# The last expert group's down projection, expert by expert in column strips, with the scatter in row strips

**Profiler page.** The page is one execution under the profiler, slowest core; times in us unless marked ns, Lnnn a source line. Parts: engine busy times, 40 slices in busy tenths (PEclk is TensorE's granted clock), DMA queues, the critical chain, the costliest instruction groups (busy, mean ns, idle before and its releaser), DMA issues.

```text
span 1054.6 us, 19386 instructions
## 1 busy us (share of the span) xinstructions
PE 996.8 (95%) x8552; PEld 921.9 (87%) x8552; DVE 627.1 (59%) x831; ACT 514.5 (49%) x693; POOL 19.6 (2%) x23
## 2 busy tenths in 40 slices
PE   7999999999999999999996677799999999999998
PEld 6999999899989999997673455499999999999998
DVE  6798789868766875443110110189985755555566
ACT  5576497844675563532110111277566653443453
POOL 0000021001000000000000000000000000000000
PEclk9999999999999999998998988899999999999999
DMA  7665453446245458688999999955323255555531
GB/s 288 240 240 190 170 200 126 171 155 231 78 162 199 155 205 314 234 358 362 421 419 421 420 421 421 401 196 182 133 81 130 103 218 199 200 176 190 194 121 41
DMA packets 34871, 241.74 MB, mean 229 GB/s; under 512 B 4064, under 2 KB 4448, under 8 KB 6368
## 3 DMA queue, kind: packets, MB, share of 16 engines
q1 hardware_dynamic: 33264, 233.32, 58.2%
q0 software_dynamic: 1232, 6.99, 1.8%
q10 hardware_dynamic: 288, 0.15, 0.1%
HBM read 239.36 MB, written 1.08 MB: 228 GB/s over the span
## 4 chain that ended last, share of the span: by engine, by line
PE 77%; DMA 11%; DVE 7%; ACT 2%; SPq 2%; issue 1%; DVEq 0%
PE ps L473 18%; PE ps L475 18%; PE ps L474 18%; DMA raw<-in_c_weights 6%; PE ps L562 4%; PE ps L1263 3%; DMA wr<-in_c_weights 3%; DMA T8b<-in_c_weights 3%; SPq L3030 2%; DVE wlo L2026 1%; PE ps L1222 1%; PE ps L951 1%; DVE xs L2252 1%; PE ps L1290 1%; PE ps L846 1%
## 5 line engine op out<-in xcount | busy, mean ns | idle before, releaser
L2026 DVE TENSOR_TENSOR wlo<-raw,whi 128x2048 fp32r<-128x2048 f32 (+1 forms) x119 | 271.2, 2282 | 111.8 <-ACT whi L1374 111.4
L473 PE MATMUL ps<-XUh,whi 128*128 128x256 f32 x992 | 280.6, 283 | 0.0
L474 PE MATMUL ps<-XUl,whi 128*128 128x256 f32 x992 | 276.5, 279 | 0.0
L475 PE MATMUL ps<-XUh,wlo 128*128 128x256 f32 x992 | 276.5, 279 | 0.0
L1374 ACT ACTIVATE whi<-raw 128x2048 fp32r<-128x2048 f32 (+1 forms) x119 | 225.0, 1893 | 48.9 <-PE ps L475 40.0
L474 PEld LDWEIGHTS ps<-XUl,whi 128*128 128x128 f32 x992 | 188.1, 190 | 0.7 <-issue 0.5
L473 PEld LDWEIGHTS ps<-XUh,whi 128*128 128x128 f32 x992 | 186.5, 188 | 1.9 <-issue 1.7
L475 PEld LDWEIGHTS ps<-XUh,wlo 128*128 128x128 f32 x992 | 186.4, 188 | 0.0
L1263 PE MATMUL ps<-wr,Xg 128*32 128x256 f32 x432 | 52.3, 449 | 24.8 <-DMA raw<-in_c_weights 10.4
L1263 PEld LDWEIGHTS ps<-wr,Xg 128*32 128x32 f32 x432 | 27.1, 129 | 37.7 <-issue 35.7
L2953 DVE SCALAR_TENSOR_TENSOR sphs<-sphs,wsl,ps 128x256 f32<-128x256 f32 x8 | 3.8, 481 | 90.5 <-ACT sphs L1991 72.1
(11 more groups left out here) (623 smaller groups left out, 2358.3 us busy)
## 6 DMA issues: line engine op xcount, KB each, us to landing
raw<-in_c_weights SPq DMA_DIRECT2D x137, 1024.0 KB, 4.9
wr<-in_c_weights SPq DMA_DIRECT2D x38, 1024.0 KB, 26.4
xhi<-in_c_weights SPq DMA_DIRECT2D x12, 1024.0 KB, 25.5
xlo<-in_c_weights SPq DMA_DIRECT2D x12, 1024.0 KB, 26.4
extra<-in_c_weights SPq DMA_DIRECT2D x10, 1024.0 KB, 27.5
acb<-sums POOLq DMA_DIRECT2D x4, 1024.0 KB, 5.1
T<-in_c_weights SPq DMA_DIRECT2D x4, 1024.0 KB, 24.4
T8b<-in_c_weights SPq DMA_DIRECT2D x4, 1024.0 KB, 25.6
```

The costliest lines, as they stand in the source:

```text
L473: pe.matmul(ps, h(k), xh(k), start=start and k == 0, stop=False, skip_group_check=loose)
L474: pe.matmul(ps, h(k), xl(k), start=False, stop=False, skip_group_check=loose)
L475: t = pe.matmul(ps, l(k), xh(k), start=False, stop=stop and k == kt - 1, skip_group_check=loose)
L2026: dve.tensor_tensor(l[:, 0:n], r, h[:, 0:n].bitcast(F32), ALU.subtract).then_inc(*did("w_lo", "split", i))
```

**Timings so far.**

| | us |
|---|---|
| median of 3 runs | 1048.99 (1046.64 to 1057.67) |
| the profiled execution | 1056.46 |
| its span, first to last instruction | 1054.6 |
| PE busy in the span | 996.8 (95%) |
| DVE busy | 627.1 (59%) |
| ACT busy | 514.5 (49%) |

**Computes.**

```python
def hierarchical_moe(h, ...):              # 32 experts, two of them chosen for each token
    ...
    combine = jnp.sum(one_hot(expert_id, 32) * w_top[..., None], axis=1)
    hg = jnp.einsum('td,edf->tef', t, w_gate)      # d = 1024, f = 256
    hu = jnp.einsum('td,edf->tef', t, w_up)
    act = jax.nn.silu(hg) * hu * combine[:, :, None]
    y = jnp.einsum('tef,efd->td', act, w_down)
h = h + hierarchical_moe(rms_norm(h, norm_moe), ...)
return rms_norm(h, norm_final)             # goes on into the second block
```

**Modification.** For the last group only, the four experts are done one after the other. Down of one expert e: its 1024 columns are four quarters q of 256, and quarter q goes to column strip q, so that the 32 slots of the expert stand four times, in partitions 32q to 32q+31 of one bank (2 or 3, by turns), each time with another quarter of the columns. The result is copied to `Yq[:, e, :]` (128 x 256), by ACT for experts 0 and 2 and by DVE for 1 and 3. Then the scatter of that expert: strip q, 32 rows, is multiplied with `PTq` in row strip q and added into bank 4 + q. `PTq` has for each of the four experts a table in which the 32 slots stand in all four row strips; DVE makes it with eight instructions while it would wait for the last gate, from new constants in `c_slots`. Adding to H goes tile by tile, once the last expert is in; ACT makes the first four tiles of `XP` ahead of the rounding of `hz`'s second piece and the other four behind it.

```diff
+    strips = 128 * 7 + 32 * np.arange(8)[None, :] + p[:, None] % 32
...
+    PTq, Yq = sb("PTq", [128, 4, 256], F32, xu_at), sb("Yq", [128, 4, 256], F32, xu_at + 8 * KB)
...                                                   (pe_last)
-        dps = [tbank.take("down", f, among=(2 + f,))[0] for f in range(2)]
         w.wait_ge(*at_("emptied", "turn"))
-        for e in range(28, 32):
-            w.wait_ge(*at_("loaded", expert["down", e]))
-        for f in range(2):
+        w.wait_ge(*at_("last", "pt"))
+        for e in range(4):
+            i = expert["down", 28 + e]
+            w.wait_ge(*at_("loaded", i))
             for k in range(2):
-                for e in range(4):
-                    o = 32 * e
-                    i = expert["down", 28 + e]
-                    t = pe.matmul(dps[f][o:o + 32, :], aT[:, k, o:o + 32], plain_of(i)[:, k, 512 * f:512 * f + 512], start=k == 0, stop=k == 1)
-                    ...
-        w.wait_ge(*at_("last", "pt"))
-        for d in range(8):
-            w.wait_ge(*at_("emptied", "down", d // 4))
-            ps = psum[4 + d // 2][:, 256 * (d % 2):256 * (d % 2) + 256]
-            t = pe.matmul(ps, Y[:, 128 * d:128 * d + 128], PT[:, :], start=False, stop=True, skip_group_check=True)
-            ...
+                for q in range(4):
+                    o = 32 * q
+                    t = pe.matmul(psum[2 + e % 2][o:o + 32, 0:256], aT[:, k, 32 * e:32 * e + 32], plain_of(i)[:, k, 256 * q:256 * q + 256],
+                                  start=k == 0, stop=k == 1)
+            t.then_inc(*did("w_used", "used", i))
+            w.wait_ge(*at_("last", "quarters", e))
+            for h in range(2):
+                for q in range(4):
+                    o = 32 * q
+                    t = pe.matmul(psum[4 + q][:, 256 * h:256 * h + 256], Yq[o:o + 32, e, 128 * h:128 * h + 128], PTq[o:o + 32, e, :],
+                                  start=False, stop=e == 3, skip_group_check=True)
+                    if e == 3 and h == 1:
+                        t.then_inc(*did(f"last_y{q}", "last", "y", q))
...                                                   (act_program)
-        w.wait_ge(*at_("last", "down"))
-        copy(Y[:, 0:512], tbank.ps("down", 0)[:, :]).then_inc(*tbank.emptied("down", 0))
+        for e in (0, 2):
+            w.wait_ge(*at_("used", expert["down", 28 + e]))
+            copy(Yq[:, e, :], psum[2 + e % 2][:, 0:256]).then_inc(*did("quarters_act", "last", "quarters", e))
...
-        ahead(first["hz"] + 1, end)
-        for c in range(4):
-            w.wait_ge(*at_("moe", "added", c))
-            gained("n_pre2", H, final_pre, c)
+        for k in range(8):
+            if k == 4:
+                ahead(first["hz"] + 1, end)
+            w.wait_ge(*at_("moe", "added", k))
+            copy(XP[:, k, :], H[:, k, :], scale=final_pre[:, k:k + 1]).then_inc(*did("norm_act", "n_pre2", "x", k))
...                                                   (dve_program)
-        w.wait_ge(*at_("used", expert["down", 31]))
-        dve.tensor_copy(Y[:, 512:1024], tbank.ps("down", 1)[:, :]).then_inc(*tbank.emptied("down", 1))
-        for j in range(4):
-            ...
+        for e in (1, 3):
+            w.wait_ge(*at_("used", expert["down", 28 + e]))
+            dve.tensor_copy(Yq[:, e, :], psum[2 + e % 2][:, 0:256]).then_inc(*did("quarters_dve", "last", "quarters", e))
+        for k in range(8):
+            w.wait_ge(*at_("last", "y", k // 2))
+            dve.tensor_tensor(H[:, k, :], H[:, k, :], psum[4 + k // 2][:, 256 * (k % 2):256 * (k % 2) + 256], ALU.add).then_inc(
+                *did("joined", "moe", "added", k))
...                                                   (dve_sparse)
+            if g == 7:
+                w.wait_ge(*at_("gx", 7, 1))
+                for e in range(4):
+                    dve.tensor_scalar(PTq[:, e, :], posrow[:, 0, :], sid[:, 8 + e:9 + e], None, ALU.is_equal).then_inc(*did("moe_dve"))
+                w.wait_ge(*now("moe_dve"))
+                for e in range(4):
+                    t = dve.scalar_tensor_tensor(out=PTq[:, e, :], in0=posrow[:, 1, :], scalar=sid[:, 8 + e:9 + e], in1=PTq[:, e, :],
+                                                 op0=ALU.is_equal, op1=ALU.add)
+                t.then_inc(*did("last_dve", "last", "pt"))
             w.wait_ge(*at_("moe", "silu", g))
...
                 t.then_inc(*did("last_dve", "last", "shs"))
+                return
```

More of the change, by code:

```diff
@@ L145, in constants @@
     reset = np.tile((np.arange(1024) % 64 != 0).astype(np.float32)[None, :], (128, 1))
+    strips = 128 * 7 + 32 * np.arange(8)[None, :] + p[:, None] % 32
     slots = np.concatenate([np.tile(np.arange(128, dtype=np.float32)[None, :], (128, 1)),
-                            (128 * np.arange(16)[None, :] + p[:, None]).astype(np.float32)], axis=1)
+                            (128 * np.arange(8)[None, :] + p[:, None]).astype(np.float32), strips.astype(np.float32)], axis=1)
     return {"c_slots": slots, "c_mat": cst, "c_masks": masks.reshape(128, 7 * 128).astype(np.uint8), "c_reset": reset}
@@ L1340, in pe_last @@
         t.then_inc(*did("last_pe", "last", "turn"))
-        dps = [tbank.take("down", f, among=(2 + f,))[0] for f in range(2)]
         w.wait_ge(*at_("emptied", "turn"))
-        for e in range(28, 32):
-            w.wait_ge(*at_("loaded", expert["down", e]))
-        for f in range(2):
+        w.wait_ge(*at_("last", "pt"))
+        for e in range(4):
+            i = expert["down", 28 + e]
+            w.wait_ge(*at_("loaded", i))
             for k in range(2):
-                for e in range(4):
-                    o = 32 * e
-                    i = expert["down", 28 + e]
-                    t = pe.matmul(dps[f][o:o + 32, :], aT[:, k, o:o + 32], plain_of(i)[:, k, 512 * f:512 * f + 512], start=k == 0, stop=k == 1)
[L1351 to L1354, removed]
-        w.wait_ge(*at_("last", "pt"))
-        for d in range(8):
-            w.wait_ge(*at_("emptied", "down", d // 4))
-            ps = psum[4 + d // 2][:, 256 * (d % 2):256 * (d % 2) + 256]
-            t = pe.matmul(ps, Y[:, 128 * d:128 * d + 128], PT[:, :], start=False, stop=True, skip_group_check=True)
-            if d % 2:
-                t.then_inc(*did("last_pe", "last", "y", d // 2))
+                for q in range(4):
[11 more added lines that the diff above has]
+                        t.then_inc(*did(f"last_y{q}", "last", "y", q))
     def act_program(act):
@@ L2615, in dve_program @@
         w.done = held_
-        w.wait_ge(*at_("used", expert["down", 31]))
-        dve.tensor_copy(Y[:, 512:1024], tbank.ps("down", 1)[:, :]).then_inc(*tbank.emptied("down", 1))
-        for j in range(4):
-            w.wait_ge(*at_("last", "y", j))
-            dve.tensor_tensor(H[:, 2 * j:2 * j + 2, :], H[:, 2 * j:2 * j + 2, :], halves(psum[4 + j]), ALU.add).then_inc(
-                *did("joined", "moe", "added", j))
+        for e in (1, 3):
[5 more added lines that the diff above has]
+                *did("joined", "moe", "added", k))
         state["split"] = moe1
@@ L2630, in dve_program @@
             f = slice(4 * i, 4 * i + 4)
-            for c in (2 * i, 2 * i + 1):
-                w.wait_ge(*at_("moe", "added", c))
+            for k in range(4 * i, 4 * i + 4):
+                w.wait_ge(*at_("moe", "added", k))
             dve.tensor_tensor(T8[:, f, :], H[:, f, :], H[:, f, :], ALU.mult).then_inc(*did("norm_dve", "n_final", "sq"))
@@ L2931, in dve_dense @@
         dve.memset(Xg[:, :, :], 0.0).then_inc(*did("dense_dve", "dense", "xg"))
+        dve.memset(PTq[:, :, :], 0.0).then_inc(*did("last_dve", "last", "pt"))
         dve.memset(shs[:, :], 0.0).then_inc(*did("last_dve", "last", "shs"))
-        dve.memset(PT[:, :], 0.0).then_inc(*did("last_dve", "last", "pt"))
     def dve_sparse(dve, w):
@@ L2966, in dve_sparse @@
                                          op0=ALU.is_equal, op1=ALU.add)
-            if g == 7:
-                t.then_inc(*did("last_dve", "last", "pt"))
-                return
             t.then_inc(*did("moe_dve", "moe", "pt", g))
@@ L3015, in pool_program @@
         pool.dma_start(slots[:, :], I["c_slots"]).then_inc(*did("slots", "dma", "slots", by=16))
-        w.wait_ge(*at_("moe", "added", 3))
+        w.wait_ge(*at_("moe", "added", 7))
         pool.dma_start(masks[:, :], I["c_masks"]).then_inc(*did("reset", by=16))
```

**Effect.** The kernel now needs 0.59% more time.

The changed kernel takes 1060.74 us at the median of 13 runs, against 1053.41 for the kernel before in the same session: a ratio of 1.0059 with an interval of 1.0033 to 1.0086, which on 1050 us is 6.2 us (3.5 to 9.0); the two medians by themselves lie 7.3 apart. One execution of 1427.92 us, far off all others, is left out of the comparison. Both medians lie above the 1048.99 that the prediction started from, so 1060.74 is inside its range of 1050 to 1062 but above its 1055.2; the difference between the two kernels is what it can be held to. The profiled execution took 1059.69 us with a span of 1057.9.

What follows compares the result with a forecast made beforehand. PE, with 77% of the span, was taken as the bound. Start -0.7, waits and exposed adds +5.0, hq's wlo +1.9 sum to +6.2 us: 1055.2 from a median of 1048.99, range 1050 to 1062.

Steps and rivals of the forecast that it cites:

- The start: Ahead of the first down: expert 28 can begin once aT is ready, without waiting for the fourth weight; gain 0.66 us.
- The rival on the early start: Not slower: early aT lets experts 28 to 30 finish before the last weight lands; at best 1047.4 us; chance 0.09.
- The waits behind the copies: Down and scatter: in-order PE waits for each expert's copy, periods 2.77 or 2.82 us; with exposed adds +5.0 us.
- The sign given for it: Profile after: four bursts of down, each followed by 0.7 to 0.9 us of idle PE.
- Four row strips together: Scatter: four 32-row strips run side by side, 16 rounds in all as before; 10.3 us more if one after the other.
- The rival of strips that run in part: Scatter strips run only partly together or not at all: 1058.6 us two at a time, 1065.5 one; chance 0.14.
- The change of strip form: Seven array changes between down and scatter: 0.14 us lost to scatter; next down 0.32 us after the last scatter round starts.
- The adds and XP: Between last scatter and hz: first add, first XP tile and the step to PE are exposed, hz's first record at 688.96.
- hq's wait: Ahead of hq: PE waits 1.9 us for DVE's late wlo, which had only 0.27 us to spare before.
- For nothing: PTq's eight DVE instructions, about 3.3 us, fit in DVE's 18.40 us wait; masks' transfer and SP's weights also cost nothing.
- The rival in which the experts hide behind the transfers: Same as the rival on the early start: needs 8.4 us between aT and the last landing; chance 0.09.

Runs made afterwards that it cites:

- the constant products: 14 products of constants on PE ahead of its wait for the last up weights: ratio 1.0020 in the kernel before, 1.0024 in the changed kernel with pairs, whi first.
- whi first: Changed kernel, but ACT rounds hz's second piece (whi) ahead of all eight XP tiles; timed 6.0 us over the kernel before (1.4 to 10.6).
- pairs, whi first: Changed kernel with down and scatter in the order 0 1, 0 1, 2 3, 2 3 and whi ahead of XP: 1051.28 us, ratio 0.9995.
- scatter by strip: Changed kernel with the scatter's two loops exchanged, both halves of one strip adjacent in PE's queue; one run, hz 12.02 us after first down.
- the new tail: Kernel before with only the adds by tile and XP 0 to 3, whi, XP 4 to 7: ratio 1.0014 (0.9978 to 1.0049).
- both edits: Changed kernel with the next expert's down ahead of the scatter and whi ahead of XP: 1052.29 us, ratio 1.0029.
- the two kernels with one run each: Changed kernel with the scatter's loops exchanged, and changed kernel with PE waiting for all four down weights first; no ratio given.

**Why the prediction was right, and which terms were mis-sized.**

*The start* is the term that was furthest off: 0.66 predicted, 1.77 measured. In the profiled execution of before aT was 0.67 ahead of the landing; after, it was ready at 674.40, 1.68 ahead. The distance changes from execution to execution, and I took one execution's for the kernel's. The rival on the early start had the effect, an earlier aT, but not its cause. It put it down to the last up at full clock; yet the up took 5.89 us before and 5.82 after, from its first record to the end of its last, each time in part at the lower clock. What moved is its start. PE comes out of a stand of 4.8 us, which the last section describes, 1.65 us behind the landing of up's last weight before (667.24 to 668.89), and 0.87 behind it after:

```profile
639.12 27.00 DMA wr<-in_c_weights
666.12 0.87 issue
666.99 5.34 PE ps L1333 x63
```

In the nine traces without the constant products this delay and the lead of aT over the fourth landing add up to 2.3 to 2.6 us each time, the lead being 0.65 to 1.90. The run that waits for all four weights prices the early start of the changed kernel: about 1.7 us.

*The waits behind the copies* held as a mechanism, with smaller sizes. The periods are 2.65 with ACT and 2.69 with DVE, not 2.77 and 2.82: a copy starts 0.07 behind the burst, not 0.10, and PE resumes 0.05 behind the copy, not 0.15 (674.45 + 1.07 = 675.52, copy from 675.59 to 675.98, PE at 676.03). PE's idle time behind a burst is 0.50 or 0.55. The sign given for it, 0.7 to 0.9, was too large even for the prediction's own terms, which give 0.63 or 0.68 (0.10 + 0.38 or 0.43 + 0.15). From first down to hz that makes 11.94 instead of 12.34. That PE's order is the cause, and not the number of strips or instructions, is shown by putting the next down ahead of the scatter: 9.21.

*Four row strips together* held without loss: the four begin within 20 ns, and a round lasts 0.216 us, against 0.214 for the undivided scatter. The rival of strips that run in part falls: a block takes 1.08 us to the next down, with its start and the change of form in it. The Trainium skill (TensorE: Matmul & The Clock Gate, Measured speedup vs the span model) gives 3.07 times for four row tiles; by that a block would take an estimated 1.13 us (16 x 0.216 / 3.07), and the trace lies a little below it.

*The change of strip form* costs less than a round's tail: the last scatter round starts at 676.78, the next down at 677.10. That is 0.32, as predicted, of which 0.11 are more than a round. The Trainium skill (TensorEngine Tiling (Array Packing), Key Properties) says that a change of tiling mode drains TensorE; the trace shows a loss, smaller than the 0.16 that a whole record tail would be.

*The adds and XP* are exposed for 1.19 us, 1.10 predicted. Before, the scatter hid them.

*hq's wait* is 1.50, and the step 1.66, against 1.9. The mechanism was right in that wlo comes late because DVE waits for whi on ACT, with only 0.27 to spare before. But the prediction let the lateness of the adds and the place of whi run into one number. They add up to more than their parts: 0.31 for the late adds alone, 0.44 for the place of whi alone, 1.66 for both. With whi first the wait is 0.15, so most of this term goes with a choice that can be undone by itself.

*For nothing* held: PTq's eight instructions lie on DVE from 654.59 on, ahead of a wait of 15.5 us. The shift at hq is there at the end (357.40 and 357.57 us from hq on).

*Chances.* By the trace the rebuild costs 4.5 us, by the times 6.2; the predicted 6.2 lies in the interval, as does 4.5. That it meets the timed value to the tenth is chance, since the start was 1.1 too small, the waits and hq 0.6 too large. The prediction also held that under 1% cannot be told from no change; the interval, 0.3% to 0.9%, does not reach zero, though the two paces of the last section are in these times. The rival in which the experts hide behind the transfers happened in part: 1.7 of the 8.4 us that it needed.

What I did not see: the gap of PE ahead of the last up. I read the 6.30 busy of 9.00 us from 668 on the earlier trace rows as weights on their way and a low clock, and did not look at what stands right ahead of it; the last section tells.

**What to carry to other kernels.**

Splitting a step so that it can start earlier puts a copy between its parts, and an in-order engine stands behind each copy unless the next part's first half is issued ahead of the wait. Before splitting, list what the old long step hides (here the adds, XP, and 0.27 us of slack on wlo): it comes out from under cover even where the split itself costs nothing. Price an earlier start by the time between the operand and the transfer it waited for, over several executions, and not by the length of the transfer.

**What the runs showed of the hardware.**

*PE stands 4.8 to 5.0 us at a branch.* In each of the eleven traces PE's records end with the last gate product and begin again 4.75 to 5.03 us later (before 664.04 to 668.89, after 662.10 to 666.99), whether the last weight of up landed 0.60 us ahead of the restart (pairs, whi first) or 1.75 (scatter by strip). Where PE resumes with the last up, only this time behind the landing can be won back, not the whole gap. The trace of before has one compare-and-branch record over this stretch, the jump over the dense way (count; shortest, median and longest in ns; first and last start):

```profile
L904 PEldq COMPARE_BRANCH  x1: 6028/6028/6028, 662.6 to 662.6; - x1
```

The products of constants that stand behind the branch begin only after the gap, so it isn't the weights. PE's other compare-and-branch in that trace (L898) takes 89 ns. What in this one takes the time was not tried. The traces hold one sign: in all eleven a packet of 16 KB of the queue that the profile's page calls instruction (q8) starts 3.45 to 3.74 us behind the start of the branch record (666.10 in before), and PE's next record follows 2.5 to 2.8 us behind that. So a wait for code is the likely cause, but it is not shown. The granted clock falls in the gap or soon behind it: the last up takes 5.34 us in the chain of the changed kernel, and 3.71 where the products stand between the gap and the up.

*The old order has its own exposure to the clock.* In the run with the new tail aT came 1.57 us ahead of the landing, PE was idle for 2.12 us, and the granted clock fell inside the old down (0.81 in the stretch, a down 1.7 us longer). The changed kernel works through that time at full clock (1.00 in its stretch); with its early start taken away PE idles for 2.14 us, and it loses 1.4 the same way.

*Two paces of the feed-forward products.* From 840 to 1000 us the granted clock is 1.00 in every trace, but PE issues 1353 to 1358 records in seven of them, the kernel before and the changed one among these, and 1410 or 1411 in the one with both edits and in before with the new tail. (In the two kernels with one run each the window opens on an earlier part of the program, and its count, 1375 and 1379, can't be compared.) First the changed kernel, then the one with both edits:

```profile
840.00:1000.00 160.00, 160.00 (x1353) 159.69 (x1352) 89.23 (x64) 70.26 (x57) 0.00 (x0) 1.00 0.55 198
```

```profile
840.00:1000.00 160.00, 160.00 (x1411) 159.84 (x1410) 90.05 (x63) 69.34 (x54) 0.00 (x0) 1.00 0.57 204
```

That is 0.118 and 0.113 us a record. From hq to the end it makes some 357 to 358 us or 351, 6.5 us apart (351 too in the two kernels with one run each). A form of the old kernel and forms of the new one have the faster pace, others of both the slower. The code of this stretch is the same in all of them. The cause stays open. It is as large as the effect under study, and the timed differences of this case can be no sharper than the shares of the two paces allow; the stations in the traces are.
